# First stretch of a two-block network: convolution gates, running sums and group norm reordered, latent queries interleaved, three slots of later work moved

**Profiler page.** One profiled execution on the slowest core, in us unless ns is written; L12 is line 12 of the kernel. 1 busy time (PEld: TensorE's weight loads), 2 busy tenths in 40 slices (PEclk: granted clock), 3 DMA queues, 4 the chain that ended last, 5 costly groups with the idle time before them and its releaser, 6 DMA issues.

```text
span 1799.6 us, 28114 instructions
## 1 busy us (share of the span) xinstructions
PE 1566.7 (87%) x11196; PEld 1250.2 (69%) x11196; DVE 902.5 (50%) x2350; ACT 564.6 (31%) x1558; POOL 335.5 (19%) x319
## 2 busy tenths in 40 slices
PE   4999999999989777656786989786899999999998
PEld 4888878889965332111554877562579999989998
DVE  5653474652667666666878655667353210321200
ACT  0112225840244344434483221336424100132000
POOL 0000000000143334444333221335300000020000
PEclk9999999999999787878898999897999999999999
DMA  9873348381499999999999999999977988746884
GB/s 397 348 277 104 137 121 254 119 333 44 164 420 394 421 421 422 421 419 421 385 407 415 420 421 420 421 417 373 415 282 253 324 292 296 258 166 221 288 290 137
DMA packets 85587, 564.08 MB, mean 313 GB/s; under 512 B 8864, under 2 KB 17600, under 8 KB 18000
## 3 DMA queue, kind: packets, MB, share of 16 engines
q0 software_dynamic: 39776, 289.46, 39.3%
q1 hardware_dynamic: 38000, 248.70, 37.6%
q10 hardware_dynamic: 7680, 24.11, 4.1%
HBM read 558.01 MB, written 4.23 MB: 312 GB/s over the span
## 4 chain that ended last, share of the span: by engine, by line
PE 67%; DMA 16%; DVE 8%; ACT 5%; issue 2%; POOL 1%; ACTq 0%; SPq 0%; DVEq 0%
PE PS L1106 31%; PE PS L747 13%; DMA ring<-in_stream_dram 6%; PE PS L1073 6%; DMA AUX<-in_peer_uv_dram,SCR 6%; DMA CONV<-in_peer_uv_dram,SCR 4%; PE PS L1053 2%; PE PS L947 2%; PE PS L969 2%; PE PS L811 2%; PE PS L786 1%; DVE AUX L2490 1%; PE PS L1006 1%; ACT PROJ L1718 1%; PE PS L1148 1%
## 5 line engine op out<-in xcount | busy, mean ns | idle before, releaser
L1106 PEld LDWEIGHTS PS<-H,ring 128*128 128x128 f32 x2176 | 251.9, 195 | 28.9 <-issue 28.0
L1106 PE MATMUL PS<-H,ring 128*128 128x128 f32 x2176 | 258.5, 280 | 6.5 <-DMA ring<-in_stream_dram 5.4
L1073 PE MATMUL PS<-AUX,PROJ 64*64 64x512 f32 x920 | 153.8, 750 | 121.3 <-ACT PROJ L1718 121.0
L1106 PEld LDWEIGHTS PS<-PROJ,ring 128*128 128x128 f32 x1760 | 203.0, 195 | 24.7 <-issue 13.7
L1106 PE MATMUL PS<-PROJ,ring 128*128 128x128 f32 x1760 | 208.7, 279 | 7.4 <-DMA ring<-in_stream_dram 6.9
L747 PE MATMUL PS<-H,ring 128*128 128x256 f32 x896 | 197.5, 381 | 0.0
L1472 POOL DMA_INDIRECT AUX<-in_peer_uv_dram,SCR x122 | 136.9, 1122 | 296.9 <-PE PS L1073 265.2
L747 PEld LDWEIGHTS PS<-H,ring 128*128 128x128 f32 x896 | 169.7, 191 | 24.6 <-issue 2.1
L2490 DVE CUSTOM_DVE_ANT_0 AUX<-AUX,PROJ 128x1024 f32<-128x1024 f32 x122 | 147.9, 1220 | 64.7 <-DMA AUX<-in_peer_uv_dram,SCR 64.6
L1073 PEld LDWEIGHTS PS<-AUX,PROJ 64*64 64x64 f32 x920 | 29.0, 153 | 205.0 <-ACT PROJ L1718 193.0
L2490 DVE CUSTOM_DVE_ANT_0 CONV<-CONV,PROJ 128x1024 f32<-128x1024 f32 x100 | 123.0, 1236 | 59.8 <-DMA CONV<-in_peer_uv_dram,SCR 59.8
(11 more groups left out here) (407 smaller groups left out, 2140.8 us busy)
## 6 DMA issues: line engine op xcount, KB each, us to landing
ring<-in_stream_dram SPq DMA_DIRECT2D x172, 1024.0 KB, 6.6
AUX<-in_stream_dram SPq DMA_DIRECT2D x52, 1024.0 KB, 4.9
AUX<-in_ada_dram POOLq DMA_DIRECT2D x16, 1024.0 KB, 9.9
PROJ<-in_ada_dram ACTq DMA_DIRECT2D x4, 1024.0 KB, 19.9
AUX<-in_ada_dram SPq DMA_DIRECT2D x4, 1024.0 KB, 20.2
AUX<-in_stream_dram ACTq DMA_DIRECT2D x4, 1024.0 KB, 13.4
PROJ<-in_stream_dram ACTq DMA_DIRECT2D x3, 1024.0 KB, 38.2
bias_skewed<-AUX ACTq DMA_DIRECT2D x1, 3072.0 KB, 37.3
```

The lines of the kernel that those rows point to most:

```text
L1073: mm = pe.matmul(y_half(t, r)[64 * c:64 * c + 64, :], DIAG[turn % ND][rows, :], UV[b][rows, D + 512 * c:D + 512 * (c + 1)], start=(k == 0) ...
L1106: mm = pe.matmul(acc2(u, n)[:, c * P:(c + 1) * P], w[:, k, c * P:(c + 1) * P], src, start=(g == 0 and k == 0 and (c == 0 or groups == 1)), ...
```

**Timings so far.**

- runs, median (lowest to highest): 1806.98 us (1804.71 to 1809.32)
- profiled execution, own time: 1801.48 us
- its span: 1799.6 us
- PE busy: 1566.7 us, 87%
- DVE busy: 902.5 us, 50%
- ACT busy: 564.6 us, 31%
- GpSimd (POOL) busy: 335.5 us, 19%
- HBM read and written: 562.26 MB, 312 GB/s over the span
- chain that ended last: PE 67%, DMA 16%, DVE 8%, ACT 5%
- mean granted TensorE clock: 0.936

**Reference program.**

```python
def mamba2_branch(z, xbc, dt_raw, conv_w, conv_b, dt_bias, a_log, d_skip, norm_w):
    xbc = jax.nn.silu(causal_depthwise_conv(xbc, conv_w, conv_b))
    ...
    y = ssd_chunked_scan(xh, dt, a, ...)            # cum = jnp.cumsum(dtc * a_gr, axis=1) inside
    y = y + d_skip.astype(f32)[:, None] * xh
    y = y.reshape(bsz, s, SSD_D_INNER) * jax.nn.silu(z.astype(f32))
    y = rms_norm(y.reshape(bsz, s, SSD_GROUPS, SSD_D_INNER // SSD_GROUPS),
                 norm_w.reshape(SSD_GROUPS, -1)).reshape(bsz, s, SSD_D_INNER)
    return y.astype(z.dtype)

# first block
        y_ssd = mamba2_branch(...) @ w_ssd_branch[l]
        g_attn, g_ssd = jnp.split(jax.nn.sigmoid(g_logits), N_BRANCHES, axis=-1)
        mixed = (g_attn * y_attn + g_ssd * y_ssd) @ w_out[l]

# second network, sparse attention: 16 heads of 64, latent of 128
    q_lat = jnp.einsum('bshd,hdc->bshc', q, w_uk) * ATT_SCALE
    ...
    p = jax.nn.softmax(logits, axis=-1).astype(c.dtype)
```

**Patch.**

- ACT applies the 24 silus of the convolution before it takes out the first gate projection, and takes out the second gate projection after the silu of Z and the square root, not before them.
- At head 4 DVE copies the running sums out before the variance of head 3, not after it.
- The group norm is done for each group on stream 0 first, and for stream 1 after the last attention projection has been taken. `ssd_tile` waits accordingly, and so does the load of the second query tile.
- The 16 latent queries of a stream are issued in turns between two PSUM banks, one head on partitions 0 to 63 and the next on 64 to 127, instead of bank by bank.
- In the slots, the first pair of exponentials goes from slot 229 to 228, its normalisation from 232 to 231, and one norm of the second network from slot 139 to 140.

```diff
--- before.py
+++ after.py
@@ -693,7 +693,7 @@
                     sp.wait_ge(S(f"tile_used{s}"), t // SLOTS - 2)
                     sp.dma_start(ring[:, s, :], io["stream"][t + OUT_TILES]).then_inc(S(f"tile_landed{s}"), 16)
                     sp.wait_ge(S("homes_landed"), 128)
-                    sp.wait_ge(S("ys_ready"), 4 * GROUPS)
+                    sp.wait_ge(S("ys_ready"), 8 * GROUPS)
                     sp.dma_start(UV[3], io["stream"][t + OUT_TILES + 1]).then_inc(S("homes_landed"), 16)
                     continue
                 else:
@@ -942,8 +942,8 @@
                 o, w = ssd_bank(t), ssd_weights(i).rearrange("p (k n) -> p k n", k=DC)
                 for c in range(2):
                     for k in range(DC):
-                        if u == 0 and t == 0 and c == 0:
-                            pe.wait_ge(S("ys_ready"), DC * g + k + 1)
+                        if t == 0 and c == 0:
+                            pe.wait_ge(S("ys_ready"), 4 * GROUPS * u + DC * g + k + 1)
                         mm = pe.matmul(o[:, c * P:(c + 1) * P], w[:, k, c * P:(c + 1) * P], YS[:, DC * g + k, us(u)],
                                        start=(g == 0 and k == 0 and c == 0), stop=(g == 1 and k == DC - 1), skip_group_check=True)
                 if u:
@@ -1186,13 +1186,16 @@
                 pe.wait_ge(S("ukuv_landed"), 16)
                 wait_col_taken(pe, u, "att_in", 5)
                 wait_col_taken(pe, u, "att_in", 6)
-                for q in range(4):
-                    o = open_bank(pe, ("ql", u, q))
-                    for e, h in enumerate(query_heads(q)):
-                        a, b = 64 * (h % 2), 64 * (h % 2) + 64
-                        mm = pe.matmul(o[:, e * P:(e + 1) * P], UK[a:b, h // 2, :], QT2[u][a:b, h // 2, :],
-                                       start=True, stop=True)
-                    made(mm, ("ql", u, q))
+                for q in (0, 2):
+                    banks = [open_bank(pe, ("ql", u, q + r)) for r in range(2)]
+                    for e in range(4):
+                        for r in range(2):
+                            h = query_heads(q + r)[e]
+                            a, b = 64 * (h % 2), 64 * (h % 2) + 64
+                            mm = pe.matmul(banks[r][:, e * P:(e + 1) * P], UK[a:b, h // 2, :], QT2[u][a:b, h // 2, :],
+                                           start=True, stop=True)
+                            if e == 3:
+                                made(mm, ("ql", u, q + r))
 
             def logits(u, b):
                 m, w = HEADS_IN[u], KEYS_OF[u]
@@ -1598,15 +1601,14 @@
                     act.wait_ge(S("ada_tiles"), 24 * DC)
                     act.dma_start(SELH, io["selh"]).then_inc(S("bias_consts_landed"), 16)
                     act.dma_start(RELB, io["relb"]).then_inc(S("bias_consts_landed"), 16)
-            g_out(0)
-
             for c in range(24):
                 act.wait_ge(S("conv_sum"), c + 1)
                 act.activation(CONV[:, c, :], CONV[:, c, :], ACT.Silu).then_inc(S("conv_ready"), 1)
-            g_out(1)
+            g_out(0)
             act.activation(Z[:, :, :], Z[:, :, :], ACT.Silu).then_inc(S("z_ready"), 1)
             act.wait_ge(S("da_var"), HEADS)
             act.activation(MIX[:, :, :], MIX[:, :, :], ACT.Sqrt).then_inc(S("da_rstd"), 1)
+            g_out(1)
 
             def segment(h):
 
@@ -1936,7 +1938,7 @@
                     relu_dots(0)
                 if n == 220:
                     latent_queries_out(0)
-                if n in (229, 232):
+                if n in (228, 232):
                     probs_exp(0, 2 * (n == 232))
                     probs_exp(0, 2 * (n == 232) + 1)
                 if n in (234, 238):
@@ -2223,6 +2225,11 @@
                     did(dve.tensor_scalar(X_SHIFT, b, ALPHA, None, ALU.mult))
                     settle()
                     did(dve.tensor_tensor(H_SHIFT, H_SHIFT, mod[:, 24:32], ALU.add))
+                if h == 4:
+                    for t in range(TT):
+                        wait_made(dve, f"cum{t}")
+                        taken(dve.tensor_copy(cum[:, t, :], bank(f"cum{t}")[:, 0:32]), f"cum{t}")
+                        wait_taken(dve, f"cum{t}")
                 if h:
                     head_var(h - 1)
                 if h == 3:
@@ -2236,11 +2243,6 @@
 
                     dve.scalar_tensor_tensor(dtA[:, :, :], dt_[:, :, :], -1.0, over(arow[:, 0, :], TT), ALU.mult, ALU.mult)\
                         .then_inc(S("dta_ready"), 1)
-                if h == 4:
-                    for t in range(TT):
-                        wait_made(dve, f"cum{t}")
-                        taken(dve.tensor_copy(cum[:, t, :], bank(f"cum{t}")[:, 0:32]), f"cum{t}")
-                        wait_taken(dve, f"cum{t}")
 
 
             head_var(HEADS - 1)
@@ -2301,13 +2303,13 @@
                 settle()
                 dve.tensor_tensor(a[:, 0, :], a[:, 0, :], a[:, 1, :], ALU.add).then_inc(S("squares_added"), 1)
 
-            def group_norm(g):
+            def group_norm(g, u):
                 wait_taken(dve, ("gn", g))
-                did(dve.reciprocal(AUX[:, 28 + g, :], AUX[:, 28 + g, :]))
+                did(dve.reciprocal(AUX[:, 28 + g, us(u)], AUX[:, 28 + g, us(u)]))
                 settle()
                 for k in range(4 * g, 4 * g + 4):
-                    dve.scalar_tensor_tensor(YS[:, k, :], YS[:, k, :], pc("ssd_norm_w", k), AUX[:, 28 + g, :], ALU.mult, ALU.mult)\
-                        .then_inc(S("ys_ready"), 1)
+                    dve.scalar_tensor_tensor(YS[:, k, us(u)], YS[:, k, us(u)], pc("ssd_norm_w", k), AUX[:, 28 + g, us(u)],
+                                             ALU.mult, ALU.mult).then_inc(S("ys_ready"), 1)
 
             did(dve.tensor_tensor(IDENT64, ident[:, 0:64], ident[:, 64:P], ALU.add))
             dve.wait_ge(S("g_ready"), 2)
@@ -2318,12 +2320,12 @@
             add_squares(2)
             add_squares(3)
             attn_out(2)
-            group_norm(0)
-            group_norm(1)
+            for g in range(GROUPS):
+                group_norm(g, 0)
             attn_out(3)
-            group_norm(2)
-            group_norm(3)
-            dve.wait_ge(S("ys_ready"), 4 * GROUPS)
+            for g in range(GROUPS):
+                group_norm(g, 1)
+            dve.wait_ge(S("ys_ready"), 8 * GROUPS)
 
             def ssd_taken(u, t):
                 ssd_made(dve, u, t)
@@ -2762,7 +2764,7 @@
                 if n == 136:
                     norm2(0)
                     gain2(0)
-                if n == 139:
+                if n == 140:
                     rms2(0, "mix0", "mix_g", 0)
                 if 144 <= n < 148:
                     rec_conv(0, 2 * (n - 144), 2)
@@ -2798,7 +2800,7 @@
                     keep_top(0, range(2 * (n - 220), 2 * (n - 220) + 2))
                 if 226 <= n < 230:
                     shift_logits(0, n - 226)
-                if n in (232, 235):
+                if n in (231, 235):
                     normalise(0, 2 * (n == 235))
                     normalise(0, 2 * (n == 235) + 1)
                 if 245 <= n < 249:
```

**Effect.** New time over old: 0.9857, so faster.

The changed kernel takes 1781.41 us (median, 1780.35 to 1783.61), the kernel before 1808.06 us (1804.71 to 1809.32) on the same chip. The ratio is 0.9857, 95% interval 0.984 to 0.9875: 1.4% faster, or 25.8 us. That is five times the 5.2 us that were forecast (from a time before of 1806.98 us), and outside the range of 1796.5 to 1807 us.

The account below looks back on a forecast made before the run. PE was taken to bound the first stretch and tail, DMA at 421 GB/s the expert slots between; 2.2 + 1.7 + 1.0 + 0.3 = 5.2 us (0.29%) gave 1801.8 us, between 1796.5 and 1807.

Parts of the forecast that it names:

- the 4.9 us forecast for it: First stretch and tail: 2.2 us for the silus, 1.7 for the group norm, 1.0 for the latent queries.
- The moved slots: In the expert slots, the moved slots may mend small gaps, 0.3 us.
- The copies of the running sums: At head 4, copying the running sums out earlier was taken to be worth nothing.
- A wait of PE priced at itself: Before the slots, PE's waits of 2.17 us (silus) and 1.70 us (group norm) go, giving 2.2 and 1.7 us.
- the forecast of 2.2 us: Before the transposes, silus put first end before PE's second gate projection, so PE's wait of 2.17 us goes.
- Half-width operations: Group norm on DVE by streams: about 0.28 us against 0.41 whole, reciprocal about 0.9 us against 1.75.
- the forecast's way to a slower kernel: Half-width DVE operations cost as much as whole; PE waits some 8 us for its output bank; about 1812 us; slower 0.06.
- Latent queries by halves of the array: In the tail, stream 1's latent queries take 2.79 us on PE; alternating array halves saves perhaps 1 us.
- That the first stretch's gain reaches the end: A wait leaving PE's order before the slots starts gathers earlier; bytes stay the same, so the end moves with it.

**Why the prediction was wrong.**

The main cause of the measured outcome: the change is worth 1.4%, 25.8 us where 5.2 were forecast, and about half of that are three slot numbers which were forecast at 0.3 us. With those three numbers alone the old kernel took 1792.09 us beside 1802.71 us, a ratio of 0.9935 (0.9919 to 0.9951), 11.7 us; with everything but them, 1792.47 us, 10.3 us. The other half, about twice the 4.9 us forecast for it, is PE waits in the first stretch that went, with 3.41 us at a granted clock of 0.50 behind two of them, and 0.7 us of latent queries.

**The moved slots, forecast 0.3 us, measured 11.7 us (8.8 to 14.6).** This step failed. It took the expert slots to be bound by DMA everywhere, from one stretch of 100 us at 421 GB/s, and gave the moved slots 0.3 us without a row. At the two places where slots were moved the DMA rate dips: the page of before has 385 GB/s from 855 to 900 us and 373 from 1215 to 1260 us, beside 412 to 422 in most slices around them. Table by stretch around the exponentials of slots 229 and 232, kernel before, then changed (columns: length, busy of PE, PEld, DVE, ACT, POOL, granted clock, DMA share, GB/s):

```profile
1222.00:1262.00 40.00, 25.91 (x154) 8.93 (x148) 28.76 (x76) 25.33 (x83) 22.51 (x17) 0.70 0.94 365
```

```profile
1211.00:1251.00 40.00, 26.69 (x196) 10.74 (x189) 28.37 (x79) 27.93 (x92) 26.28 (x20) 0.83 1.00 405
```

while the 100 us from which the forecast took its pace, 421 GB/s before, are as they were:

```profile
700.00:800.00 100.00, 63.65 (x341) 18.17 (x339) 63.71 (x155) 40.68 (x128) 41.59 (x39) 0.75 1.01 420
```

At 365 instead of 405 GB/s, 40 us lose 1.6 MB, about 4 us of transfer between these two traces. The trace of before was the slowest of its kind: the five traces without the move show 364 to 390 GB/s there (from 12 us before the first batch to 28 us after it), the three with it 394 to 405. Where the rate is lost is seen in the timeline before:

```profile
1234.12 1.28 ACT L1834 ACT_TABLE_LOAD   x1
...
1240.99 1.99 PE L1073 MATMUL PS<-AUX,PROJ 64*64 64x512 f32 x8 [4.86 <-ACT PROJ L1718]
...
1242.80 1.28 ACT L1834 ACT_TABLE_LOAD   x1
...
1243.28 0.94 POOL L1472 DMA_INDIRECT AUX<-in_peer_uv_dram,SCR  x1 [5.90 <-PE PS L1073]
...
1249.67 1.99 PE L1073 MATMUL PS<-CONV,PROJ 64*64 64x512 f32 x8 [3.74 <-ACT PROJ L1718]
...
1252.46 0.94 POOL L1472 DMA_INDIRECT CONV<-in_peer_uv_dram,SCR  x1 [4.97 <-PE PS L1073]
```

A batch of eight exponentials, with a table load of 1.28 us ahead of it and one behind it, keeps ACT from making the slots' weights for 5.79 us (1234.12 to 1239.91 us). PE stands 4.86 us and frees no buffer, GpSimd issues no gather for 5.90 us, and the DMA share falls to 0.94. Three slots later the next batch comes, and GpSimd stands another 4.97 us. After the change:

```profile
1219.48 1.28 ACT L1836 ACT_TABLE_LOAD   x1
...
1226.36 3.69 PE L1073 MATMUL PS<-AUX,PROJ 64*64 64x512 f32 x16 [5.66 <-ACT PROJ L1720]
...
1228.64 0.94 POOL L1475 DMA_INDIRECT AUX<-in_peer_uv_dram,SCR  x1 [2.74 <-PE PS L1073]
...
1229.22 1.28 ACT L1836 ACT_TABLE_LOAD   x1
...
1237.99 1.29 POOL L1475 DMA_INDIRECT CONV<-in_peer_uv_dram,SCR  x1 [3.94 <-PE PS L1073]
```

The batches start 9.7 us apart instead of 8.7. PE's wait behind the first batch isn't shorter (5.66 us), but PE then adds two slots in one go (x16), and GpSimd's idle times are 2.74 and 3.94 us instead of 5.90 and 4.97. Its last gather ahead of the first idle time was issued 5.5 us after the batch began (1224.97 against 1219.48 us), and 2.3 us before the change (1236.44 against 1234.12 us). With the exponentials and their normalisation alone moved the idle times are 2.73 and 3.33 us, so it is this move that shortens them. The norm moved from slot 139 to 140 has the same shape on DVE: it stood 4.96 us for a root, and 3.05 us once one more dot product was made ahead of it. That move alone took 1798.05 us, ratio 0.9976 (0.9964 to 0.9989), 4.3 us. The exponentials and their normalisation alone took 1800.92 us beside 1803.71 us, ratio 0.9981 (0.9963 to 0.9999), 3.4 us. That the idle times of GpSimd are what the 3.4 us come from is read from the traces; no run took the table load or the exponentials away. That the parts give 7.7 us and the three together 11.7 lies within the intervals, and whether they help each other stays open.

**The copies of the running sums, forecast as worth nothing.** This step failed. They sat behind a reciprocal of 1.75 us and held a PSUM bank that PE's next scores needed. PE waited 2.02 us for the copy; with only the copies moved the stretch of heads 4 to 7 on PE took 55.6 us instead of 59.5. The time of that kernel was 1801.21 us beside 1802.71 us, ratio 0.9985 (0.997 to 1.0), 2.7 us with zero at the edge. The wait stood in the list of waits of before and was not tied to the moved lines.

**A wait of PE priced at itself.** This step failed where the clock followed. The group norm was forecast at 1.7 us, its wait. With only the group norm made by stream the wait of 1.70 us went and the granted clock over 395 to 415 us rose from 0.91 to 1.00; PE was 4.1 us earlier, and the kernel took 1797.74 us beside 1803.71 us, ratio 0.9969 (0.9949 to 0.999). The wait of 2.02 us for the running sums was likewise followed by 3.41 us at a granted clock of 0.50. The wait of 2.17 us for the silus was not (1.00 behind it), and there the forecast of 2.2 us fits: PE's stretch from the silus through the group norm fell by 6.5 us in the changed kernel, of which 4.1 are the group norm's and 2.4 are left. No run moved the silus alone.

**Half-width operations.** The forecast took a DVE operation on one stream's 128 tokens to cost less than one on 256. The step held: a half-width reciprocal takes 0.95 us (0.9 forecast) where a whole one took 1.75, a half-width multiplication of the norm 0.35 us on average where a whole one took 0.48, stream 0 is normed 8.2 us after its first reciprocal begins (8 forecast), and PE never waited for the norm of stream 1. So the forecast's way to a slower kernel, half-width operations as dear as whole ones, did not come.

**Latent queries by halves of the array.** Right in kind, a little too large: 2.79 us became 2.06, 0.7 us where 1 us was forecast. That 1 us was the author's estimate; no row gave it. The recorded loads took 2.63 us bank by bank and 1.89 us in turns. In both traces the matmul records of one PSUM bank start 112 ns apart behind the bank's first. Bank by bank the records of the second bank began 0.5 us after those of the first (1575.10 and 1574.58 us), and the last five started alone (1576.65 to 1577.09 us); in turns the records of two banks started side by side from the first (1555.92 us) to the last (1557.70 us). How much of the 112 ns is the load of the weights was not shown.

**That the first stretch's gain reaches the end.** The forecast let every us that leaves PE's order before the slots reach the end. In the changed kernel it held. With the slot numbers put back the other parts alone were worth 10.3 us (7.6 to 13.2), and PE's lead of 9.0 us over the kernel before, taken at the same matmul at 520 us, was still 7.5 us at 851 us. It is no rule: with the group norm by stream alone PE was 4.6 us ahead of a comparable trace after the group norm and only 1.1 us ahead at 854 us. Of the tail's 2.5 us between the two profiles 0.7 are the latent queries. The rest is a stretch at half clock from 1593.5 to 1596.9 us (granted clock 0.50 in the trace of before) that comes and goes: without the new order of the queries the tail took 487.8 us in three traces and 486.1 in three, with it 485.3 and 485.4.

**What to carry to other kernels.**

Where many pieces of side work are placed beside a pipeline that is bound by DMA, take the table of DMA share and GB/s around each moved piece, not one average: where the rate dipped here (385 and 373 GB/s beside 412 to 422), one slot more or less between two bursts of side work on one engine was worth 4.3 us (2.0 to 6.5) at one place and 3.4 us (0.2 to 6.7) at the other. Price a wait of PE together with the matmuls behind it, by the granted clock of that stretch: here 3.41 us at a granted clock of 0.50 went together with a wait of 1.70 us, and PE was 4.1 us earlier, while behind the wait of 2.17 us the clock was 1.00 and nothing more than the wait was to be had. For each moved instruction ask which PSUM bank or buffer it frees, and look for its line in the list of waits: copies of 0.19 us each held up PE for 2.02 us, behind a reciprocal of 1.75 us.

**What the runs showed of the hardware.**

Waits of PE of 1.54 to 2.17 us were followed by matmuls at half clock (3.41 us at a granted clock of 0.50), or not, and which of the two it was differed by place. Of the traces that had each wait, the 1.70 us ahead of the output projection was followed by it in 5 traces of 5, the 1.54 us ahead of the layer norm's sum in 7 of 8, the 2.02 us at head 4 in 4 of 5, and the 2.17 us ahead of the transposes in 0 of 6. Over 20 us around such a place the granted clock is 0.91; 3.41 us at 0.50 are 1.7 us of full clock lost. By PE's order it cost 1.6 us at head 4 (59.5 us with the wait and the half clock, 57.9 with the wait alone), and at the output projection 2.4 us went beside the wait (4.1 less 1.70). So the same wait brought such a cost in some traces and not in others. Table by stretch over the layer norm's wait, which the change doesn't touch: before, then changed.

```profile
440.00:460.00 20.00, 18.21 (x145) 17.77 (x144) 4.95 (x12) 4.78 (x11) 0.00 (x0) 0.91 0.00 1
```

```profile
440.00:460.00 20.00, 17.65 (x151) 17.22 (x152) 9.65 (x40) 8.58 (x18) 1.71 (x2) 1.00 0.03 6
```
